# One outer branch around the overflow blocks, and expert weight loads issued in halves, in a two-layer hybrid encoder step with experts

## The chip, the cores and the metric

One core of one Trainium2 chip runs the whole program. The metric is the device time of one execution in microseconds, the median of several runs; lower is better.

## The reference

The program does one inference step of two layers for 256 prompt tokens and 32 sample tokens, 1024 wide, in float32. Layer 0 mixes with SSD and gated delta-rule heads, layer 1 with a gated linear recurrence. Each layer ends in a mixture of 32 experts, in 4 groups of 8, where every token goes to its two best experts of one group:

```python
def hier_moe(x, w_group, w_router, w_gate, w_up, w_down):
    ...
    expert = g_sel[:, None] * MOE_EXPERTS_PER_GROUP + top_i
    ...
    def expert_rows(args):
        xb, e = args
        hid = jax.nn.silu(xb @ w_gate[e]) * (xb @ w_up[e])
        return hid @ w_down[e]

def run_trunk(...):
    h = x
    for li in range(DEPTH):
        u = rms_norm(h, w['norm_mix'][li])
        ...
        h = h + mix
        ffn = hier_moe(rms_norm(h, w['norm_ffn'][li]), ...)
        h = h + ffn.astype(h.dtype)
    y = rms_norm(h, w['norm_final'])
```

The experts' weights are three matrices of 2 MB each (gate, up and down), 32 experts, 2 layers.

## The kernel before

All 288 tokens are done at once. In an expert stage every expert has 32 slots for tokens, and four experts make a quad, for which the tokens' rows are gathered, transposed (`turn`), multiplied expert by expert (`gate_up`, `turn_hidden`, `down`) and added back into h (`place` on PE, `add` on DVE). The SyncE queue issues the three 2 MB loads of each expert into one of three buffers, each as soon as PE is done with the expert that held it. Experts with more than 32 tokens need extra blocks: the program holds 5 quads of them per layer (`EXTRA_QUADS`) with a second set of semaphores, each under a condition on the number of extra blocks, which is read at run time. SyncE, GpSimd, ScalarE, VectorE and TensorE each carry their own copy of these conditions, at the end of each layer's expert stage and ahead of the next norm. In the profiled execution 64 experts' weights were loaded, 32 for each layer. After layer 0 the next norm, its transposes on PE and layer 1's projections follow; after layer 1 the last norm and the stores of y.

Of the kernel before, what the change touches and what calls it, by code (L numbers as in the profile page):

```python
# [10 lines left out]
TILES = 3  # L11
# [23 lines left out]
QUAD = P // SLOTS  # L35
# [3 lines left out]
BUFFERS = 3  # L39
# [35 lines left out]
def build(nc, ins, outs):  # L75
# [9 lines left out]
    with ctx:  # L85
# [236 lines left out]
        def loads_before(l, s):  # L322

            return l * len(range(s, EXPERTS, BUFFERS))
# [5 lines left out]
        def _(sp):  # L330
# [49 lines left out]
            def load_expert(s, e, free, signals):  # L380

                for buf, w, name, done in ((wgb, wg_dram, "wg", "gu_ps"), (wub, wu_dram, "wu", "gu_ps"),
                                           (wdb, wd_dram, "wd", "y_ps")):
                    if free is not None:
                        sp.wait_ge(S[done], free)
                    if name == "wd":
                        src, dst = w[bass.ds(e, 1)].rearrange("a p k f -> p (a k) f"), buf[s]
                    else:
                        src, dst = w[bass.ds(e, 1)].rearrange("a p f -> p (a f)"), buf[s].rearrange("p a b -> p (a b)")
                    sp.dma_start(dst, src).then_inc(signals[name], 16)  # L390

            slots = [{n: S[f"{n}{s}"] for n in ("wg", "wu", "wd")} for s in range(BUFFERS)]

# [5 lines left out]
            def moe_loads(l, next_loads):  # L399
                load_expert(1, l * EXPERTS + 1, None, slots[1])  # L400
                store_rows(l)
                for b in range(2, BUFFERS):
                    load_expert(b, l * EXPERTS + b, None, slots[b])

                for b in range(BUFFERS, EXPERTS):
                    load_expert(b % BUFFERS, l * EXPERTS + b, l * EXPERTS + b - BUFFERS + 1, slots[b % BUFFERS])
                sp.wait_ge(S["y_ps"], (l + 1) * EXPERTS - 2)
                next_loads()
                sp.wait_ge(S["y_ps"], (l + 1) * EXPERTS)
                count = sp.value_load(extra_e[0:1, l, EXTRA:EXTRA + 1], min_val=0, max_val=EXTRA)  # L410
                X = extra_signals[l]
                for c in range(EXTRA_QUADS):
                    with sp.If(count > QUAD * c):
                        for x in range(QUAD * c, QUAD * (c + 1)):
                            e = sp.value_load(extra_e[0:1, l, x:x + 1], min_val=0, max_val=2 * EXPERTS - 1)
                            load_expert(0, e, None, X)
                            sp.wait_ge(X["y_ps"], x + 1)


            sp.wait_ge(S["cat_ready"], 3)  # L420
# [33 lines left out]
        def _(pool):  # L454
# [32 lines left out]
            for l in range(2):  # L487

                pool.wait_ge(S["xn_stored"], 16 * TILES * (l + 1))
                pool.wait_ge(S["xnT_ps"], 6 * (2 * l + 2))  # L490
                nc.gpsimd.memset(xg, 0.0).then_inc(S["xg_zero"], 1)
                pool.wait_ge(S["xg_zero"], l + 1)
                pool.wait_ge(S["route_done"], 2 * l + 1)

                def gather(c, done):
                    nc.gpsimd.indirect_dma_start(
                        out=xg, out_offset=None, in_=xn_dram,
                        in_offset=bass.IndirectOffsetOnAxis(ap=gidx[:, c:c + 1], axis=0),
                        bounds_check=TOK - 1, oob_is_err=False).then_inc(done, 16)

                for c in range(QUADS):
                    if c:
                        pool.wait_ge(S["xg_T"], l * QUADS + c)
                    gather(c, S["xgathered"])
                X = extra_signals[l]
                count = pool.value_load(extra_e[0:1, l, EXTRA:EXTRA + 1], min_val=0, max_val=EXTRA)
                for c in range(EXTRA_QUADS):
                    with pool.If(count > QUAD * c):
                        if c:
                            pool.wait_ge(X["xg_T"], c)  # L510
                        else:
                            pool.wait_ge(S["xg_T"], (l + 1) * QUADS)
                        gather(QUADS + c, X["xgathered"])
                if l == 0:

                    for i in range(TILES):
                        L, c0 = LEN[i], AT[i]
                        pool.wait_ge(S["hg_ex"], i + 1)
                        nc.gpsimd.tensor_tensor(hK[i][:, :, 0:L], hk[:, :, c0:c0 + L], hEq[:, :, 0:L], ALU.mult)
                        nc.gpsimd.tensor_tensor(hQ[i][:, :, 0:L], hq[:, :, c0:c0 + L], hE[:, :, 0:L], ALU.mult  # L520
                                                ).then_inc(S["hg_in"], 1)
# [3 lines left out]
        def _(act):  # L525
# [131 lines left out]
            def moe_act(l):  # L657
# [25 lines left out]
                X = extra_signals[l]  # L683
                count = act.value_load(extra_e[0:1, l, EXTRA:EXTRA + 1], min_val=0, max_val=EXTRA)
                act.wait_ge(S["placed_ps"], 3 * (l + 1) * QUADS)
                for c in range(EXTRA_QUADS):
                    with act.If(count > QUAD * c):
                        for q in range(QUAD):
                            work(X, q, QUAD * c + q, 3 * c)

            moe_act(0)
            squares(2)
# [57 lines left out]
        def _(dve):  # L750
# [334 lines left out]
            def moe_dve(l):  # L1085
# [8 lines left out]
                def weigh(N, c):  # L1094
                    V.tensor_scalar(weight, tokens, slot_token[:, c:c + 1], slot_gate[:, c:c + 1],
                                    ALU.is_equal, ALU.mult).then_inc(N["weight_ready"], 1)
# [35 lines left out]
                X = extra_signals[l]  # L1132
                count = dve.value_load(extra_e[0:1, l, EXTRA:EXTRA + 1], min_val=0, max_val=EXTRA)
                dve.wait_ge(S["h_added"], before + 3)
                for c in range(EXTRA_QUADS):
                    with dve.If(count > QUAD * c):
                        weigh(X, QUADS + c)
                        xT_evac(X, c, xT[0])
                        for q in range(QUAD):
                            gated(X, QUAD * c + q)  # L1140
                        for t in range(TILES):
                            add(X, 3 * c, t)
                        dve.wait_ge(X["h_added"], 3 * c + 3)
                V.memset(none, 0.0).then_inc(S["h_ready"], TILES)

            norm(1)
# [91 lines left out]
        def _(pe):  # L1238
# [249 lines left out]
            def moe_pe(l):  # L1488
# [73 lines left out]
                for c in range(QUADS):  # L1562
                    n4 = l * QUADS + c
                    pe.wait_ge(S["xT_ready"], n4 + 1)
                    for q in range(QUAD):
                        b = QUAD * c + q
                        n, s = l * EXPERTS + b, b % BUFFERS
                        loaded = 16 * (loads_before(l, s) + b // BUFFERS + 1)
                        pe.wait_ge(S[f"wg{s}"], loaded)
                        pe.wait_ge(S[f"wu{s}"], loaded)  # L1570
                        gate_up(S, s, n, xT[c % 2], q)
                        if q == 0 and c:
                            pe.wait_ge(S["y_ready"], n)
                            pe.wait_ge(S["weight_ready"], n4)
                            place(S, 3 * n4 - 3, 0)
                        if q == 1 and c + 1 < QUADS:
                            pe.wait_ge(S["xgathered"], 16 * (n4 + 2))
                            turn(S)
                        turn_hidden(S, n)
                        if q == 0 and c:  # L1580
                            place(S, 3 * n4 - 3, 1)
                        pe.wait_ge(S[f"wd{s}"], loaded)
                        down(S, s, n)
                        if q == 0 and c:
                            place(S, 3 * n4 - 3, 2)
# [4 lines left out]
                    place(S, before, t, LAST_BANKS[t])  # L1590
                X = extra_signals[l]
                count = pe.value_load(extra_e[0:1, l, EXTRA:EXTRA + 1], min_val=0, max_val=EXTRA)
                for c in range(EXTRA_QUADS):
                    with pe.If(count > QUAD * c):
                        if c == 0:
                            pe.wait_ge(S["h_added"], before + 3)
                        pe.wait_ge(X["xgathered"], 16 * (c + 1))
                        turn(X)
                        pe.wait_ge(X["xT_ready"], c + 1)
                        for q in range(QUAD):  # L1600
                            x = QUAD * c + q
                            pe.wait_ge(X["wg"], 16 * (x + 1))
                            pe.wait_ge(X["wu"], 16 * (x + 1))
                            gate_up(X, 0, x, xT[0], q)
                            turn_hidden(X, x)
                            pe.wait_ge(X["wd"], 16 * (x + 1))
                            down(X, 0, x)
                        pe.wait_ge(X["y_ready"], QUAD * (c + 1))
                        pe.wait_ge(X["weight_ready"], c + 1)
                        for t in range(TILES):  # L1610
                            place(X, 3 * c, t)

            norm(1)
            moe_pe(0)
# [171 lines left out]
```

## Time and profile before

| | |
|---|---|
| time, median of 3 runs | 1888.39 us (1887.3 to 1893.02) |
| profiled execution, its own time | 1889.64 us |
| its span in the trace | 1887.8 us |
| PE busy | 1302.6 us, 69% |
| DVE, ACT busy | 476.5 us, 399.6 us |
| DMA queue q1 | 466.68 MB, 60.6% of 16 engines |
| chain that ended last | PE 48%, DMA 29%, DVE 9%, SyncE's queue 7%, issue 4% |

The span runs from the first to the last instruction of the profiled execution. The chain is followed back from the last instruction through what released each step, and its shares say which engine the time was spent on. "Issue" there is time in which an engine waited for nothing that the profile shows. A share of busy time is an average over stages with different limits, so a stage is read by its own window.

### The profile page before, as it was taken

To read this page: it belongs to the slowest core of one execution; us is meant where nothing else is said; L and a number is where in the kernel's file an instruction comes from. 1 tells how busy PE (TensorE), PEld (TensorE's weight loads), DVE (VectorE), ACT (ScalarE), POOL (GpSimd) and SP (SyncE) were. 2 spreads that over 40 slices of the span, in tenths; PEclk is the share of its full clock that TensorE was granted. 3 is DMA by queue.
4 is the path that set the end of the run, shared out by engine and by line. 5 is a ranking of instruction groups with operands and counts; after the bars stand their busy time and mean duration, and the time that the engine had idled before them with its cause. 6 is when DMAs were issued, how large, how long until landed. Compare 5 with 4: busy or idle time off the path is not lost.

```text
span 1887.8 us, 24401 instructions
## 1 busy us (share of the span) xinstructions
PE 1302.6 (69%) x10748; PEld 882.1 (47%) x10748; DVE 476.5 (25%) x843; ACT 399.6 (21%) x908; POOL 85.1 (5%) x59
## 2 busy tenths in 40 slices
PE   7999777687784755664666479897847565664663
PEld 5777556685434423332333257786434233332331
DVE  3541644542114101110111015841241011100111
ACT  3224204222300211111111213253202111111112
POOL 0000004321000000000000000100000000000000
PEclk9999958896795988887888779996859788878887
DMA  5331000000437999999999713103579999999993
GB/s 236 134 134 45 13 24 11 0 1 12 183 142 298 371 418 420 421 421 420 421 421 421 322 47 134 45 1 123 207 272 421 421 419 420 420 421 421 422 421 127
DMA packets 72546, 473.32 MB, mean 251 GB/s; under 512 B 5600, under 2 KB 15072, under 8 KB 53600
## 3 DMA queue, kind: packets, MB, share of 16 engines
q1 hardware_dynamic: 70112, 466.68, 60.6%
q0 software_dynamic: 2304, 4.72, 0.7%
q8 instruction: 104, 1.70, 0.4%
q14 instruction: 26, 0.21, 0.0%
HBM read 468.28 MB, written 6.77 MB: 252 GB/s over the span
## 4 chain that ended last, share of the span: by engine, by line
PE 48%; DMA 29%; DVE 9%; SPq 7%; issue 4%; ACT 3%; POOL 0%; DVEq 0%; ACTq 0%; POOLq 0%
DMA arena<-in_wu 24%; PE ps L1262 15%; PE ps L1526 8%; SPq L390 7%; PE ps L1476 5%; DVE arena L761 4%; DMA arena<-in_wg 4%; PE ps L1555 4%; PE ps L1545 1%; PE ps L1401 1%; PE ps L1633 1%; PE ps L1389 1%; DVE h L761 1%; PE ps L1397 1%; PE ps L1250 1%
## 5 line engine op out<-in xcount | busy, mean ns | idle before, releaser
L1262 PE MATMUL ps<-uT,arena 128*128 128x288 f32 x1216 | 302.9, 410 | 0.8 <-DVE uT L761 0.8
L1526 PE MATMUL ps<-arena,xn 128*32 128x256 f32 x2048 | 162.2, 485 | 163.5 <-issue 121.8
L1262 PEld LDWEIGHTS ps<-uT,arena 128*128 128x128 f32 x1216 | 232.0, 192 | 64.5 <-DVE uT L761 1.0
L1526 PE MATMUL ps<-arena,uT 128*32 128x256 f32 x2048 | 157.2, 474 | 122.5 <-issue 90.8
L761 DVE TENSOR_TENSOR uT<-uT,ps 64x256 f32<-64x256 f32 x64 | 27.2, 424 | 729.2 <-ACT uT L668 683.3
L1526 PEld LDWEIGHTS ps<-arena,xn 128*32 128x32 f32 x2048 | 91.2, 139 | 237.3 <-issue 221.3
L1526 PEld LDWEIGHTS ps<-arena,uT 128*32 128x32 f32 x2048 | 88.5, 136 | 192.2 <-issue 174.0
L1545 PE MATMUL ps<-arena,uT 128*32 128x256 f32 x2048 | 125.1, 384 | 21.8 <-issue 16.5
L677 ACT ACTIVATE xn<-ps 32x256 f32<-32x256 f32 x256 | 95.8, 374 | 199.4 <-PE ps L1545 107.0
L668 ACT ACTIVATE uT<-ps 64x256 f32<-64x256 f32 x64 | 24.0, 375 | 493.4 <-PE ps L1526 493.4
L1555 PE MATMUL ps<-xn,uT 128*128 128x512 f32 (+1 forms) x192 | 92.9, 609 | 18.9 <-DVE h L761 15.6
L761 DVE TENSOR_TENSOR arena<-arena 128x512 f32<-128x512 f32 (+7 forms) x115 | 87.0, 796 | 68.3 <-ACT arena L536 22.0
L761 DVE TENSOR_TENSOR h<-h,ps 128x1024 f32<-128x1024 f32 (+2 forms) x60 | 66.3, 1110 | 147.6 <-PE ps L1555 91.4
L1545 PEld LDWEIGHTS ps<-arena,uT 128*32 128x32 f32 x2048 | 69.5, 110 | 64.1 <-issue 31.2
L1476 PE MATMUL ps<-arena 128*128 128x512 f32 x192 | 87.9, 615 | 6.8 <-DMA arena<-in_w_out_ab 6.8
L1389 PE MATMUL ps<-arena 128*128 128x128 f32 (+1 forms) x304 | 39.7, 285 | 33.8 <-POOL arena L471 19.0
L1476 PEld LDWEIGHTS ps<-arena 128*128 128x128 f32 x192 | 37.6, 198 | 53.7 <-issue 53.1
L761 DVE TENSOR_TENSOR arena<-arena,ps 128x512 f32<-128x512 f32 (+3 forms) x78 | 48.1, 647 | 49.8 <-PE ps L1401 49.4
L1555 PEld LDWEIGHTS ps<-xn,uT 128*128 128x128 f32 (+1 forms) x192 | 28.7, 162 | 58.2 <-issue 33.8
L1250 PE MATMUL ps<-con,xn 128*128 128x128 f32 (+1 forms) x96 | 18.3, 371 | 51.6 <-DVE xn L772 32.0
L633 ACT ACTIVATE arena<-ps,beta 128x128 f32<-128x128 f32 (+1 forms) x152 | 39.4, 342 | 66.6 <-PE ps L1389 66.6
L1389 PEld LDWEIGHTS ps<-arena 128*128 128x128 f32 (+1 forms) x304 | 35.1, 195 | 37.7 <-issue 26.6
(276 smaller groups left out, 1283.5 us busy)
## 6 DMA issues: line engine op xcount, KB each, us to landing
arena<-in_wg SPq DMA_DIRECT2D x64, 2048.0 KB, 34.6
arena<-in_wu SPq DMA_DIRECT2D x64, 2048.0 KB, 31.2
arena<-in_wd SPq DMA_DIRECT2D x64, 2048.0 KB, 34.9
arena<-in_wA SPq DMA_DIRECT2D x11, 2048.0 KB, 7.6
arena<-in_wC SPq DMA_DIRECT2D x8, 2048.0 KB, 8.1
arena<-in_w_out_ab SPq DMA_DIRECT2D x4, 2048.0 KB, 10.2
arena<-in_w_out_c SPq DMA_DIRECT2D x2, 2048.0 KB, 11.7
xn_rows<-xn SPq DMA_DIRECT2D x4, 512.0 KB, 15.0
```

Source lines behind the costliest of these rows:

```text
L390: sp.dma_start(dst, src).then_inc(signals[name], 16)
L633: e_ = nc.scalar.activation(P8[0:L, hd, 0:L], bank(4 + f, 4, P)[0:L, j, 0:L], ACT.Copy, scale=beta[0:L, i, hd:hd + 1])
L668: nc.scalar.activation(sg[2 * SLOTS:], ps[0:2 * SLOTS, 2 + n % 2, 0:H2], ACT.Silu).then_inc(N["sg_ready"], 1)
L677: y_ = nc.scalar.activation(yb[SLOTS * q:SLOTS * (q + 1), 256 * g:256 * (g + 1)], ps[SLOTS * g:SLOTS * (g + 1), 5, 0:256], ACT.Copy)
L761: return V.tensor_tensor(out, a, b, op)
L1250: t_ = nc.tensor.transpose(bank(4 + k % 4, 4, P)[:, j, 0:L], xn[0:L, i, 4 * c + j::KD], ident[0:L, 0:L])
L1262: m_ = MM(ps[:, t % 4, 0:TOK], ring[s][:, k, (t % 4) * P:(t % 4 + 1) * P], uT[:, k, :], start=(k == 0), stop=(k == KD - 1))
L1389: m_ = MM(bank(4 + f, 4, P)[0:L, j, 0:L], Bm[k % 2][0:L, hd, 0:L], T8[0:L, hd, 0:L], start=True, stop=True)
L1476: MM(ps[:, 2 * i + n, :], src[:, k, AT[i]:AT[i] + P], w[:, c, 512 * n:512 * n + 512], start=(k == 0), stop=(k == 4 * groups - 1))
L1526: m_ = MM(ps[SLOTS * g:SLOTS * (g + 1), 2 + n % 2, 0:H2], x[:, k, SLOTS * q:SLOTS * (q + 1)], w[s][:, k, H2 * (g % 2):H2 * (g % 2 + 1)], s ...
L1545: m_ = MM(ps[SLOTS * g:SLOTS * (g + 1), 5, 0:n_], hidT[:, m, SLOTS * src:SLOTS * (src + 1)], wdb[s][:, k, n_ * g:n_ * (g + 1)], start=(k = ...
L1555: m_ = MM(ps[0:L, b + g, 0:n_], weight[:, AT[t]:AT[t] + L], yb[:, n_ * g:n_ * (g + 1)], start=True, stop=True)
```

## The change

Every load of an expert's matrix, 2 MB, is issued as two transfers of 1 MB. For gate and up each takes half of every partition's 16 KB row; for down each takes two of the four groups of rows. Both add to the same semaphore, and PE's waits count 32 for each load in place of 16. And on all five engines the five conditions on the extra blocks stand inside one more condition, that there is any extra block at all. The bodies of the conditions are the same. GpSimd's and ScalarE's edits, left out here, are of the same form as SyncE's.

```diff
@@ -385,9 +385,14 @@
                         sp.wait_ge(S[done], free)
                     if name == "wd":
                         src, dst = w[bass.ds(e, 1)].rearrange("a p k f -> p (a k) f"), buf[s]
+                        for part in range(2):
+                            sp.dma_start(dst[:, 2 * part:2 * part + 2], src[:, 2 * part:2 * part + 2]
+                                         ).then_inc(signals[name], 16)
                     else:
                         src, dst = w[bass.ds(e, 1)].rearrange("a p f -> p (a f)"), buf[s].rearrange("p a b -> p (a b)")
-                    sp.dma_start(dst, src).then_inc(signals[name], 16)
+                        for part in range(2):
+                            sp.dma_start(dst[:, 2048 * part:2048 * part + 2048], src[:, 2048 * part:2048 * part + 2048]
+                                         ).then_inc(signals[name], 16)
 
             slots = [{n: S[f"{n}{s}"] for n in ("wg", "wu", "wd")} for s in range(BUFFERS)]
 
@@ -409,12 +414,13 @@
                 sp.wait_ge(S["y_ps"], (l + 1) * EXPERTS)
                 count = sp.value_load(extra_e[0:1, l, EXTRA:EXTRA + 1], min_val=0, max_val=EXTRA)
                 X = extra_signals[l]
-                for c in range(EXTRA_QUADS):
-                    with sp.If(count > QUAD * c):
-                        for x in range(QUAD * c, QUAD * (c + 1)):
-                            e = sp.value_load(extra_e[0:1, l, x:x + 1], min_val=0, max_val=2 * EXPERTS - 1)
-                            load_expert(0, e, None, X)
-                            sp.wait_ge(X["y_ps"], x + 1)
+                with sp.If(count > 0):
+                    for c in range(EXTRA_QUADS):
+                        with sp.If(count > QUAD * c):
+                            for x in range(QUAD * c, QUAD * (c + 1)):
+                                e = sp.value_load(extra_e[0:1, l, x:x + 1], min_val=0, max_val=2 * EXPERTS - 1)
+                                load_expert(0, e, None, X)
+                                sp.wait_ge(X["y_ps"], x + 1)
 
 
             sp.wait_ge(S["cat_ready"], 3)
...
@@ -1132,15 +1140,16 @@
                 X = extra_signals[l]
                 count = dve.value_load(extra_e[0:1, l, EXTRA:EXTRA + 1], min_val=0, max_val=EXTRA)
                 dve.wait_ge(S["h_added"], before + 3)
-                for c in range(EXTRA_QUADS):
-                    with dve.If(count > QUAD * c):
-                        weigh(X, QUADS + c)
-                        xT_evac(X, c, xT[0])
-                        for q in range(QUAD):
-                            gated(X, QUAD * c + q)
-                        for t in range(TILES):
-                            add(X, 3 * c, t)
-                        dve.wait_ge(X["h_added"], 3 * c + 3)
+                with dve.If(count > 0):
+                    for c in range(EXTRA_QUADS):
+                        with dve.If(count > QUAD * c):
+                            weigh(X, QUADS + c)
+                            xT_evac(X, c, xT[0])
+                            for q in range(QUAD):
+                                gated(X, QUAD * c + q)
+                            for t in range(TILES):
+                                add(X, 3 * c, t)
+                            dve.wait_ge(X["h_added"], 3 * c + 3)
                 V.memset(none, 0.0).then_inc(S["h_ready"], TILES)
 
             norm(1)
@@ -1565,7 +1574,7 @@
                     for q in range(QUAD):
                         b = QUAD * c + q
                         n, s = l * EXPERTS + b, b % BUFFERS
-                        loaded = 16 * (loads_before(l, s) + b // BUFFERS + 1)
+                        loaded = 32 * (loads_before(l, s) + b // BUFFERS + 1)
                         pe.wait_ge(S[f"wg{s}"], loaded)
                         pe.wait_ge(S[f"wu{s}"], loaded)
                         gate_up(S, s, n, xT[c % 2], q)
@@ -1590,25 +1599,26 @@
                     place(S, before, t, LAST_BANKS[t])
                 X = extra_signals[l]
                 count = pe.value_load(extra_e[0:1, l, EXTRA:EXTRA + 1], min_val=0, max_val=EXTRA)
-                for c in range(EXTRA_QUADS):
-                    with pe.If(count > QUAD * c):
-                        if c == 0:
-                            pe.wait_ge(S["h_added"], before + 3)
-                        pe.wait_ge(X["xgathered"], 16 * (c + 1))
-                        turn(X)
-                        pe.wait_ge(X["xT_ready"], c + 1)
-                        for q in range(QUAD):
-                            x = QUAD * c + q
-                            pe.wait_ge(X["wg"], 16 * (x + 1))
-                            pe.wait_ge(X["wu"], 16 * (x + 1))
-                            gate_up(X, 0, x, xT[0], q)
-                            turn_hidden(X, x)
-                            pe.wait_ge(X["wd"], 16 * (x + 1))
-                            down(X, 0, x)
-                        pe.wait_ge(X["y_ready"], QUAD * (c + 1))
-                        pe.wait_ge(X["weight_ready"], c + 1)
-                        for t in range(TILES):
-                            place(X, 3 * c, t)
+                with pe.If(count > 0):
+                    for c in range(EXTRA_QUADS):
+                        with pe.If(count > QUAD * c):
+                            if c == 0:
+                                pe.wait_ge(S["h_added"], before + 3)
+                            pe.wait_ge(X["xgathered"], 16 * (c + 1))
+                            turn(X)
+                            pe.wait_ge(X["xT_ready"], c + 1)
+                            for q in range(QUAD):
+                                x = QUAD * c + q
+                                pe.wait_ge(X["wg"], 32 * (x + 1))
+                                pe.wait_ge(X["wu"], 32 * (x + 1))
+                                gate_up(X, 0, x, xT[0], q)
+                                turn_hidden(X, x)
+                                pe.wait_ge(X["wd"], 32 * (x + 1))
+                                down(X, 0, x)
+                            pe.wait_ge(X["y_ready"], QUAD * (c + 1))
+                            pe.wait_ge(X["weight_ready"], c + 1)
+                            for t in range(TILES):
+                                place(X, 3 * c, t)
 
             norm(1)
             moe_pe(0)
```

## Rows read from the trace of the kernel before

**Rows 1.** The page's DMA issues: operation and count, KB each, median us to landing.

```profile
arena<-in_wg SPq DMA_DIRECT2D x64, 2048.0 KB, 34.6
arena<-in_wu SPq DMA_DIRECT2D x64, 2048.0 KB, 31.2
```

**Rows 2.** Two windows: start:end, length, busy of each engine, PEclk, DMA share, GB/s.

```profile
900.00:1000.00 100.00, 58.86 (x665) 30.92 (x667) 12.98 (x16) 14.67 (x41) 0.99 (x1) 0.86 1.01 420
...
1600.00:1700.00 100.00, 60.45 (x654) 30.82 (x655) 10.63 (x14) 13.54 (x38) 0.99 (x1) 0.81 1.01 420
```

**Rows 3.** Timeline after layer 0's expert stage: start, length, instruction, idle before and releaser.

```profile
1079.77 0.07 DVE L1144 MEMSET rt<- 128x13 f32 x1 [1.43 <-issue]
...
1086.26 2.06 DVE L772 TENSOR_SCALAR xn<-h,rstd 128x1024 f32<-128x1024 f32 x3 [6.42 <-ACT rstd L536]
...
1096.67 4.69 PE L1250 MATMUL ps<-con,xn 128*128 128x128 f32 x24 [19.57 <-issue]
```

**Rows 4.** Two pieces of the chain after layer 1's expert stage: start, length, what.

```profile
1869.82 0.06 DVEq L1136
1869.88 0.15 issue
```

More of the change, by code:

```diff
@@ L506, in _ @@
                 count = pool.value_load(extra_e[0:1, l, EXTRA:EXTRA + 1], min_val=0, max_val=EXTRA)
-                for c in range(EXTRA_QUADS):
[L508 to L513, printed above, removed]
+                with pool.If(count > 0):
+                    for c in range(EXTRA_QUADS):
+                        with pool.If(count > QUAD * c):
+                            if c:
+                                pool.wait_ge(X["xg_T"], c)
+                            else:
+                                pool.wait_ge(S["xg_T"], (l + 1) * QUADS)
+                            gather(QUADS + c, X["xgathered"])
                 if l == 0:
@@ L685, in moe_act @@
                 act.wait_ge(S["placed_ps"], 3 * (l + 1) * QUADS)
-                for c in range(EXTRA_QUADS):
-                    with act.If(count > QUAD * c):
-                        for q in range(QUAD):
-                            work(X, q, QUAD * c + q, 3 * c)
+                with act.If(count > 0):
+                    for c in range(EXTRA_QUADS):
+                        with act.If(count > QUAD * c):
+                            for q in range(QUAD):
+                                work(X, q, QUAD * c + q, 3 * c)
             moe_act(0)
@@ L1134, in moe_dve @@
                 dve.wait_ge(S["h_added"], before + 3)
-                for c in range(EXTRA_QUADS):
-                    with dve.If(count > QUAD * c):
-                        weigh(X, QUADS + c)
-                        xT_evac(X, c, xT[0])
-                        for q in range(QUAD):
-                            gated(X, QUAD * c + q)
-                        for t in range(TILES):
-                            add(X, 3 * c, t)
-                        dve.wait_ge(X["h_added"], 3 * c + 3)
+                with dve.If(count > 0):
+                    for c in range(EXTRA_QUADS):
+                        with dve.If(count > QUAD * c):
[6 more added lines that the diff above has]
+                            dve.wait_ge(X["h_added"], 3 * c + 3)
                 V.memset(none, 0.0).then_inc(S["h_ready"], TILES)
@@ L1592, in moe_pe @@
                 count = pe.value_load(extra_e[0:1, l, EXTRA:EXTRA + 1], min_val=0, max_val=EXTRA)
-                for c in range(EXTRA_QUADS):
-                    with pe.If(count > QUAD * c):
-                        if c == 0:
-                            pe.wait_ge(S["h_added"], before + 3)
-                        pe.wait_ge(X["xgathered"], 16 * (c + 1))
-                        turn(X)
-                        pe.wait_ge(X["xT_ready"], c + 1)
-                        for q in range(QUAD):
-                            x = QUAD * c + q
-                            pe.wait_ge(X["wg"], 16 * (x + 1))
-                            pe.wait_ge(X["wu"], 16 * (x + 1))
-                            gate_up(X, 0, x, xT[0], q)
-                            turn_hidden(X, x)
-                            pe.wait_ge(X["wd"], 16 * (x + 1))
-                            down(X, 0, x)
-                        pe.wait_ge(X["y_ready"], QUAD * (c + 1))
-                        pe.wait_ge(X["weight_ready"], c + 1)
-                        for t in range(TILES):
-                            place(X, 3 * c, t)
+                with pe.If(count > 0):
+                    for c in range(EXTRA_QUADS):
+                        with pe.If(count > QUAD * c):
[4 more added lines that the diff above has]
+                            pe.wait_ge(X["xT_ready"], c + 1)
+                            for q in range(QUAD):
+                                x = QUAD * c + q
[9 more added lines that the diff above has]
+                                place(X, 3 * c, t)
             norm(1)
```

## The prediction

> Two separate things are changed, so I price them apart.
>
> The loads. In the stretches where experts stream, the DMA engines are the limit: their share is 1.01 and they move 420 GB/s while PE is busy about 60% [rows 2]. An expert of 6.3 MB thus takes 15 us, and PE waits for the last byte either way, since the new counts ask for both halves. Bytes and order stay the same; issues double. Each 2 MB load now takes 31 to 35 us from issue to landing [rows 1], so several lie queued and a longer issue cannot starve the engines. What remains is a fixed cost of each added transfer. No row isolates it; a share of 1.01 leaves no visible gap between transfers, so my estimate is 0 to 1% of some 900 us of streaming, 0 to 9 us. I take 3 us lost.
>
> The branches. After layer 0's last placing, DVE walks five untaken branches before its memset, 1.43 us [rows 3]. PE walks its own five and starts the next transposes only at 1096.66, 19.57 us after its last matmul, although the last xn was written at 1088.32. The releaser is "issue", nothing waited for; about 3.9 us per skipped block. The first xn tile was ready after the first of three DVE scalings of 2.06 us together, near 1086.95. With one branch PE is ready near 1081 and waits for xn instead: 9.7 us gained. DVE itself comes about 1 us earlier, which ACT and everything after follow. The projections behind are PE's, so this reaches the end. After layer 1 PE does no more; only DVE's five short steps, each 0.06 us and 0.13 to 0.17 us of issue [rows 4], are on the chain: about 0.8 us.
>
> Sum: 9.7 + 1 + 0.8 - 3 = 8.5 us gained of 1888.4, so 1880.
>
> The strongest way to the other side: 1 MB transfers run 2% below the rate of 2 MB ones over about 900 us of streaming, 18 us lost against 11.5 gained, giving 1895 us.
>
> I predict 1880 us, range 1868 to 1893; chances 0.62 faster by over 0.3%, 0.24 within 0.3%, 0.14 slower.

## The result and the profile after

The changed kernel takes 1882.04 us (median of 12 runs, 1876.47 to 1888.63), the kernel before 1888.51 us in the same comparison (12 runs, 1885.47 to 1893.02). The ratio is 0.9967, 95% interval 0.9954 to 0.998: about 6.5 us faster, a third of a per cent. The profiled execution after was the fastest of its twelve, 1876.47 us with a span of 1874.6 us, so the spans of the two profiled executions differ by 13.2 us, more than the medians do. Part of that lies ahead of the experts and varies from run to run: layer 0's first expert began at 613.00 us before and at 608.53 after, and between 610.50 and 615.51 us in the profiled executions of five experiments below. So the parts are read each by itself.

The page after, its DMA issues (columns as in [rows 1]):

```profile
arena<-in_wg SPq DMA_DIRECT2D x128, 1024.0 KB, 22.2
arena<-in_wu SPq DMA_DIRECT2D x128, 1024.0 KB, 22.2
```

Windows of the streaming stretches after, the counterparts of [rows 2]:

```profile
900.00:1000.00 100.00, 57.28 (x672) 30.64 (x676) 12.11 (x16) 14.43 (x40) 0.99 (x1) 0.87 1.02 416
...
1600.00:1700.00 100.00, 63.55 (x714) 34.25 (x706) 13.41 (x17) 15.09 (x42) 1.98 (x2) 0.84 1.02 417
```

The DMA engines are as full as before, yet move 416 to 417 GB/s where they moved 420. Loads are issued less far ahead, 22.2 us before landing and not 31 to 35, but the engines never run dry.

The timeline after layer 0's expert stage, after, the counterpart of [rows 3]:

```profile
1079.58 0.07 DVE L1153 MEMSET rt<- 128x13 f32 x1 [0.67 <-DVE h L769]
...
1086.07 2.07 DVE L780 TENSOR_SCALAR xn<-h,rstd 128x1024 f32<-128x1024 f32 x3 [6.42 <-ACT rstd L543]
...
1086.88 4.46 PE L1259 MATMUL ps<-con,xn 128*128 128x128 f32 x24 [9.21 <-DVE xn L780]
```

PE's idle time in front of its transposes fell from 19.57 to 9.21 us, and what ends it is now the first tile of xn, no longer "issue". DVE's wait before the memset fell from 1.43 to 0.67 us. The whole gap runs from PE's last placing matmuls to its first projection matmuls, before:

```profile
1071.56 5.53 PE L1555 MATMUL ps<-xn,uT 128*128 128x512 f32 x12 [1.64 <-ACT xn L677]
...
1101.74 23.58 PE L1262 MATMUL ps<-uT,arena 128*128 128x288 f32 x89 [0.38 <-DVE uT L761]
```

and after:

```profile
1072.13 5.53 PE L1564 MATMUL ps<-xn,uT 128*128 128x512 f32 x12 [1.64 <-ACT xn L684]
...
1091.73 0.51 PE L1271 MATMUL ps<-uT,arena 128*128 128x288 f32 x1 [0.38 <-DVE uT L769]
```

From the end of the first line to the start of the second that is 24.6 us before and 14.1 after.

The branches themselves have rows in the view of a source line. A branch here is the test of one condition; where the condition is false, as in all of these, the engine jumps over the block. A unit's name ending in q is its sequencer, which reads the instructions. The columns are unit, instruction, count, shortest/median/longest in ns, first and last start in us. Before, on PE, in layer 0 and then in layer 1, and on DVE and SyncE over the whole span:

```profile
L1594 PEldq COMPARE_BRANCH  x5: 4242/4861/5164, 1072.5 to 1091.9; - x5
L1594 PEldq COMPARE_BRANCH  x5: 3395/4944/5420, 1863.7 to 1882.0; - x5
L1136 DVEq COMPARE_BRANCH  x10: 56/56/72, 1078.4 to 1870.6; - x10
L413 SPq COMPARE_BRANCH  x10: 45/45/50, 1070.8 to 1864.5; - x10
```

After, on PE, both layers:

```profile
L1602 PEldq COMPARE_BRANCH  x2: 3382/3584/3787, 1073.0 to 1855.6; - x2
```

The same comparison costs 45 to 72 ns on SyncE and DVE and 3.4 to 5.4 us on PE, whose skipped blocks hold hundreds of matmuls each. PE took 24 us to walk over five of them, from 1072.5 us to its transposes at 1096.66. The walk began while PE's queued matmuls still ran, which is why only 19.57 us showed as idle.

The DMA queue that brings instructions (packets, MB, share of 16 engines) moved less over the whole program, before and then after:

```profile
q8 instruction: 104, 1.70, 0.4%
```

```profile
q8 instruction: 89, 1.46, 0.3%
```

Layer 1 has the same walk at its end. The waits of SyncE on its last instruction, the end of the program (columns: engine and line, what was waited for, us in total, times, longest), before:

```profile
SPq L85 <- PEq L85: 3.3, 1, 3.3
SPq L85 <- DMA out_y_s<-xn: 2.9, 1, 2.9
```

and after:

```profile
SPq L85 <- DMA out_y_s<-xn: 1.8, 1, 1.8
SPq L85 <- PEq L85: 0.2, 1, 0.2
```

Before, the last store of y had landed and SyncE waited 3.3 us more for PE. PE had nothing left to compute; it was still walking over the five blocks. PE's drain, one of its last two instructions, before and then after (columns as for the branches):

```profile
L85 PEldq DRAIN  x1: 66/66/66, 1887.5 to 1887.5; - x1
```

```profile
L85 PEldq DRAIN  x1: 1403/1403/1403, 1859.0 to 1859.0; - x1
```

The spans end at 1887.8 and 1874.6 us, so before it was PE that closed the program, after the stores of y. PE's last matmuls in the chain (start us, us, what), before and then after:

```profile
1862.99 5.55 PE ps L1555 x12
```

```profile
1854.83 5.55 PE ps L1564 x12
```

Before, the drain began 19 us after these had ended; after the change it began 1.4 us ahead of their end. From their end to the end of the span it is 19.3 us before and 14.2 after.

From these two traces my theory before the experiments was: the branches gain 10.6 us after layer 0 and 5.0 us at the end, 15.6 together, and the split loads lose 7 to 9. The rivals: the split is free; another engine's branches carry a good part; and, inside the loss, a cost per added transfer against a cost of the smaller packets.

### The profile page after: what moved, and what is told of

Its sections match the earlier page's. It is cut to its first block, busy times and chain, and to the rows that moved or that the text cites. A ratio compares the mean times of both kernels' runs of the same rounds, so it can differ in the third digit from the quotient of the medians.

```text
span 1874.6 us, 24553 instructions
## 1 busy us (share of the span) xinstructions
PE 1301.3 (69%) x10748; PEld 876.9 (47%) x10748; DVE 477.0 (25%) x843; ACT 400.1 (21%) x908; POOL 85.2 (5%) x59
## 4 chain that ended last, share of the span: by engine, by line
PE 42%; DMA 22%; SPq 19%; DVE 9%; issue 4%; ACT 3%; POOL 0%; DVEq 0%; ACTq 0%; POOLq 0%
PE ps L1271 15%; SPq L394 13%; DMA arena<-in_wu 13%; DMA arena<-in_wg 8%; PE ps L1535 6%; SPq L389 6%; PE ps L1485 5%; DVE arena L769 5%; PE ps L1410 1%; PE ps L1643 1%; PE ps L1398 1%; PE ps L1406 1%; PE ps L1259 1%; PE ps L1308 1%; PE ps L1501 1%
## 5 line engine op out<-in xcount | busy, mean ns | idle before, releaser
L1535 PE MATMUL ps<-arena,xn 128*32 128x256 f32 x2048 | 169.1, 501 | 163.9 <-issue 117.3
L1564 PE MATMUL ps<-xn,uT 128*128 128x512 f32 (+1 forms) x192 | 92.9, 609 | 18.9 <-DVE h L769 15.6
L1543 PE MATMUL ps<-con,uT 64*128 64x64 f32 x128 | 21.5, 248 | 38.9 <-DVE uT L769 38.9
## 6 DMA issues: line engine op xcount, KB each, us to landing
arena<-in_wg SPq DMA_DIRECT2D x128, 1024.0 KB, 22.2
arena<-in_wu SPq DMA_DIRECT2D x128, 1024.0 KB, 22.2
```

What stands on the lines that cost most here:

```text
L1535: m_ = MM(ps[SLOTS * g:SLOTS * (g + 1), 2 + n % 2, 0:H2], x[:, k, SLOTS * q:SLOTS * (q + 1)], w[s][:, k, H2 * (g % 2):H2 * (g % 2 + 1)], s ...
L1564: m_ = MM(ps[0:L, b + g, 0:n_], weight[:, AT[t]:AT[t] + L], yb[:, n_ * g:n_ * (g + 1)], start=True, stop=True)
```

## The experiments

### The branch alone

```diff
-                        for part in range(2):
-                            sp.dma_start(dst[:, 2048 * part:2048 * part + 2048], src[:, 2048 * part:2048 * part + 2048]
-                                         ).then_inc(signals[name], 16)
+                    sp.dma_start(dst, src).then_inc(signals[name], 16)
```

Against the changed kernel; the down load and PE's counts go back as well (left out here).

> The outer branch on all five engines, every load whole again (2 MB). My theory: the branch alone gains more than the whole change did. PE's first transposes after layer 0 come 10.6 us earlier and the end of the span, which was PE's walk through its untaken branches, 5.0 us earlier: 15.6 us together, so about 1873 us, with the saturated windows back at 420 to 421 GB/s. Rival: halving the loads cost nothing and the difference between the median and the traced execution is run to run variation; then the time is 1882 us, as with the full change.

Measured: 1872.14 us (6 runs) against 1888.14 for the kernel before (15 runs), ratio 0.9926, interval 0.9904 to 0.9947: 16.0 us gained. A window of its streaming:

```profile
800.00:900.00 100.00, 58.63 (x679) 30.72 (x671) 9.41 (x13) 13.54 (x38) 0.99 (x1) 0.83 1.01 421
```

The sum of the two gaps, 15.6 us, is borne out, and the split is not free.

### The split alone

```diff
-                    sp.dma_start(dst, src).then_inc(signals[name], 16)
+                        for part in range(2):
+                            sp.dma_start(dst[:, 2048 * part:2048 * part + 2048], src[:, 2048 * part:2048 * part + 2048]
+                                         ).then_inc(signals[name], 16)
```

Against the kernel before; the down load and PE's counts likewise.

> Every expert load in two halves, the branches as before. My theory: the saturated windows fall from 420.5 to 416.5 GB/s (1%), which over some 900 us of streaming costs 7 to 9 us: about 1896 us; the 19.6 us in front of PE's transposes and PE as the last engine of the span stay. Rival: the split is free and the time is 1888 to 1889 us.

Measured: 1896.16 us (7 runs) against 1888.14, ratio 1.0052, interval 1.0033 to 1.0071: 8.0 us lost. A window of its streaming, and its timeline and SyncE's last waits, which show both old gaps:

```profile
900.00:1000.00 100.00, 57.50 (x661) 30.13 (x660) 13.28 (x17) 14.68 (x41) 0.99 (x1) 0.88 1.02 416
```

```profile
1099.43 4.44 PE L1255 MATMUL ps<-con,xn 128*128 128x128 f32 x24 [19.54 <-issue]
```

```profile
SPq L85 <- PEq L85: 3.2, 1, 3.2
```

The parts add up: 16.0 gained less 8.0 lost is 8.0, against the 6.5 measured for both together, within the intervals.

### The branch on PE alone

```diff
+                with pe.If(count > 0):
                     for c in range(EXTRA_QUADS):
                         with pe.If(count > QUAD * c):
```

Against the kernel before; the whole block below is indented with it. The other four engines keep their five conditions, the loads are whole.

> The outer branch on PE alone, the other four engines and the loads as before. My theory: PE's walk is nearly all of it. PE then has one branch of 3.4 to 3.8 us in place of five of 3.4 to 5.4 us, 9.7 us come back after layer 0 and 4 to 4.4 us at the end; DVE keeps its five short steps, 1 us and 0.8 us. About 1875 us, 1 to 2 us above the branch on all engines. Rival: DVE's or SyncE's walk carries a good part; then the time is 1880 us or more.

Measured: 1875.43 us (7 runs) against 1888.14, ratio 0.9939, interval 0.9919 to 0.9959: 12.7 of the 16.0 us. PE's idle time in front of the transposes is gone with DVE's five steps still there:

```profile
1082.26 0.07 DVE L1144 MEMSET rt<- 128x13 f32 x1 [1.43 <-issue]
...
1089.56 4.70 PE L1250 MATMUL ps<-con,xn 128*128 128x128 f32 x24 [9.98 <-DVE xn L772]
```

PE's walk is most of it. By the medians the other engines' branches are worth 3.3 us, more than the 1 to 2 expected, but the two groups of runs overlap (1871.69 to 1876.70 us with the branch on all engines, 1873.11 to 1880.55 here). The traces give less: from PE's last matmul of layer 0's stage to the projections 14.3 us with the branch everywhere and 15.0 here, from its last matmul to the end of the span 14.3 and 15.0. That is 1.5 us together, close to DVE's share as expected.

### Halves by rows in place of columns

```diff
-                            sp.dma_start(dst[:, 2048 * part:2048 * part + 2048], src[:, 2048 * part:2048 * part + 2048]
+                            sp.dma_start(dst[64 * part:64 * part + 64], src[64 * part:64 * part + 64]
```

Against the changed kernel, gate and up only; each transfer now brings 64 partitions their whole 16 KB rows.

> The full change, but gate and up loads are halved by partitions (64 whole rows of 16 KB each) and not by columns (128 rows of 8 KB), so the number of transfers is that of the change and the large packets are those of before. If the cost is one of each added transfer, the windows stay at 416 to 417 GB/s and the time at 1882 us. If it is one of the smaller packets, the windows return to 420 to 421 GB/s and the time falls to about 1873 to 1876 us.

Measured: 2672.58 to 2762.18 us (4 runs), over 40% longer than the kernel before, which neither reading allowed for. A window of its streaming:

```profile
900.00:1000.00 100.00, 35.71 (x342) 16.52 (x334) 6.49 (x8) 7.96 (x22) 0.99 (x1) 0.65 1.02 210
```

The DMA engines are full at half the rate. Halving by partitions brings in an effect far larger than the one looked for, so the run decides nothing between transfers and packets. Why it is so slow was not followed.

### Many transfers with the packets of before

```diff
-                    sp.dma_start(dst, src).then_inc(signals[name], 16)
+                        for part in range(4):
+                            sp.dma_start(dst[:, part:part + 1], src[:, part:part + 1]).then_inc(signals[name], 16)
+                    else:
+                        ...
+                        sp.dma_start(dst, src).then_inc(signals[name], 16)
```

Against the kernel with the branch alone: the down load in four, gate and up whole; PE's counts for down are four times as high.

> The outer branch everywhere, gate and up loads whole, each down load in four transfers of 0.5 MB: as many added transfers as in the change (192), and all packets of the sizes of before (16 KB gate and up, 4 KB down). If the cost is one of each added transfer (16 more small packets each), the saturated windows show 416 to 417 GB/s and the time is that of the full change, 1880 to 1882 us. If it comes from halved gate and up packets, the windows show 420 to 421 GB/s and the time is that of the branch alone, 1872 us.

Measured: 1874.91 us (4 runs) against 1886.98 (13 runs), ratio 0.9937, interval 0.9916 to 0.9957. That is 3 us above the 1872 expected, with an interval that overlaps that of the branch alone, so the time by itself is not sharp; the rate is. Its window and its DMA queue (packets, MB, share of 16 engines), then the queue of the kernel before:

```profile
900.00:1000.00 100.00, 60.32 (x682) 31.52 (x674) 13.40 (x17) 15.08 (x42) 0.99 (x1) 0.86 1.01 420
```

```profile
q1 hardware_dynamic: 73184, 466.69, 61.1%
```

```profile
q1 hardware_dynamic: 70112, 466.68, 60.6%
```

There are 3,072 packets more than before, 16 for each of the 192 added transfers, and the rate is the old one.

### Few transfers with smaller packets

```diff
-    wg_dram = ins["wg"].rearrange("l e (p k) f -> (l e) p (k f)", p=P)
+    wg_dram = ins["wg"].rearrange("l e (h p k) f -> (l e) p h (k f)", h=2, p=P)
...
-                        t_ = nc.tensor.transpose(bank(0, KD, P, n=2)[:, k, :], xg[:, k::KD], ident)
+                        t_ = nc.tensor.transpose(bank(0, KD, P, n=2)[:, k, :],
+                                                xg[:, 512 * (k // 4):512 * (k // 4 + 1)][:, k % 4::4], ident)
```

Against the kernel with the branch alone; up likewise, and the norm's weights are laid out to match.

> The outer branch everywhere, every load one transfer of 2 MB, but the rows of gate and up are dealt to the partitions in another order, so that each partition gets two pieces of 8 KB from different places (the gathered tokens are transposed in the matching order): packets as small as in the change, no added transfer. If packets of half the size cost the time, the saturated windows show 416 to 417 GB/s and the time is 1880 to 1882 us. If it is the number of transfers, the windows stay at 420 to 421 GB/s and the time at 1872 us.

Measured: 1880.5 us (10 runs) against 1886.98, ratio 0.9969, interval 0.9957 to 0.9982, with this window and queue:

```profile
900.00:1000.00 100.00, 62.21 (x710) 32.89 (x702) 13.40 (x17) 14.55 (x41) 0.99 (x1) 0.86 1.02 416
```

```profile
q1 hardware_dynamic: 86496, 466.69, 61.5%
```

There are 16,384 packets more than before and no added transfer, and the rate is that of the change. The halved packets of gate and up are the cost. This run also changes the order in which memory is read: a partition's two 8 KB pieces lie 1 MB apart, where in the change they lie side by side. That both orders give 416 GB/s speaks against the order as the cause; no run separates it further.

The chain of work shows it more sharply than the rates. Two of its pieces in layer 0 are the first and the last expert's gate and up matmuls (start us, us, what), before:

```profile
613.00 5.73 PE ps L1526 x64
...
1060.94 5.34 PE ps L1526 x64
```

after:

```profile
608.53 5.46 PE ps L1535 x64
...
1060.29 6.55 PE ps L1535 x64
```

with down loads in four:

```profile
615.14 5.62 PE ps L1532 x64
...
1063.02 5.26 PE ps L1532 x64
```

with whole loads in 8 KB pieces:

```profile
613.96 5.64 PE ps L1533 x64
...
1066.70 6.25 PE ps L1533 x64
```

From the first start to the last that is 447.94 us before, 451.76 after, 447.88 with more transfers and the old packets, 452.74 with the small packets alone. The other three kernels fall in with these: 447.86 with the branch alone, 447.92 with the branch on PE alone, 452.00 with the split alone. Layer 1 gives the same two groups, 447.63 to 448.22 us with the old packets and 452.12 to 452.81 with the small ones.

## Why the prediction was right, and which of its steps failed

Forecast: 1880 us, as 9.7 us gained by PE and 1 us by DVE after layer 0, 0.8 us after layer 1, and 3 us lost to the loads, 8.5 us gained in all. Measured: 1882.04 against 1888.51 us, 6.5 us gained. The total came out close by luck: the gain was put at 11.5 us where the branches alone gave 16.0, and the loss at 3 us where the split alone gave 8.0, so two misses of 4.5 and 5 us nearly cancelled.

The main cause of the gain: at the end of each expert stage TensorE (PE) jumped over five skipped blocks, one after another, at 3.4 to 5.4 us each, and now makes one jump of 3.4 to 3.8 us. With the outer branch alone, on all engines and with whole loads, the kernel took 1872.14 us against 1888.14, and with it on TensorE alone 1875.43 us. The main cause of what was given back: gate and up loads go in 8 KB packets in place of 16 KB ones, at 416 to 417 GB/s in place of 420 to 421. With the loads in halves and the branches as before the kernel took 1896.16 us against 1888.14.

- **The gap after layer 0: right.** The prediction said that PE's 19.57 us of "issue" in front of the next transposes was its own walk, that one branch would end before the first tile of xn, and that 9.7 us of PE and about 1 us of DVE would come back. The idle time fell to 9.21 us and is ended by xn; DVE's wait fell by 0.76 us. From the end of PE's last matmul of the stage to its first projection matmul it was 24.6 us before (1077.11 to 1101.74) and 14.1 after (1077.68 to 1091.73), 10.6 gained. One size in it was too low: a jump was put at 3.9 us by dividing the idle time by five, and took 4.2 to 5.2 us in the branch rows, since the walk began 4.6 us before the idle time did. It cost the forecast nothing, because one jump is over long before xn is ready either way. The Trainium skill, page "Runtime: NRT & Kernel Launch", section "Instruction fetch mechanics", says that a taken branch to a target outside the instruction pages held on the engine waits for a DMA fetch of the target page. The trace agrees: from the start of PE's walk to its transposes the instruction queue carried 9 packets, 0.15 MB, before (1072 to 1097 us), and 2 after (1072.9 to 1087 us), while DVE and SyncE, with short blocks, took 45 to 72 ns for each condition. Over the whole program that queue carried 104 packets before and with the loads alone changed, and 89 after and with the outer condition on TensorE alone, about two fewer for each of the eight jumps saved. That a jump's time is the wait for these packets is not shown beyond that.
- **The end of the program: wrong.** The step that failed is "After layer 1 PE does no more", with 0.8 us for DVE alone. PE computes no more, but its instruction stream has to end before the program does, and its second walk ended last: the branches ran from 1863.7 us, its drain came at 1887.5, and SyncE waited 3.3 us for PE after the last store of y had landed. From the end of PE's last matmul to the end of the span it was 19.3 us before and 14.2 after: 5.0 us gained, not 0.8. The forecast 0.8 is in it, since DVE's wait fell from 1.04 to 0.30 us. With the outer branch on TensorE alone the stretch was 15.0 us, so TensorE's part is 4.3: the 3.3 us of waiting, and some 1.1 us by which SyncE's wait for the last store fell, from 2.9 to 1.8 us, also in that run. Why the store landed sooner is not shown. The chain of work that the prediction read ends with DVE's last write, and the 6.8 us from there to the end of the span were not asked about.
- **The loads, that they are the limit and do not run dry: right.** The DMA share is 1.01 to 1.02 on both sides. Loads are issued 22.2 us ahead of landing in place of 31 to 35, still more than the 15 us that one expert takes.
- **The loads, what the split costs: wrong in kind and in size.** The step that failed is "a fixed cost of each added transfer", taken as 3 us. The split alone lost 8.0 us, and the transfers themselves are not it. With each down load in four transfers and gate and up whole, which adds as many transfers as the change (192) and keeps the packets of before, the streaming of layer 0 took 447.88 us from the first expert to the last against 447.94 before, while with no added transfer and gate and up in 8 KB packets it took 452.74 us, and with the change 451.76. Layer 1 went from 448.04 to 452.12 us with the change, so the two layers together lost 3.8 + 4.1 = 7.9 us. "Bytes and order stay the same" was true and not enough. The Trainium skill, page "DMA: Bandwidth & Descriptors", section "Why small descriptors are slow (HBM only)", gives each packet a fixed overhead inside the engine. The trace agrees in direction, for packets far larger than the page's example: an estimate from 7.9 us of lost streaming and 16,384 added gate and up packets, 1,024 for each of 16 engines, is 8 ns for each packet.
- **The other side.** The strongest way to a slower kernel was put as a rate 2% lower, 18 us lost, and 1895 us. The rate did fall, but by 1% (420 to 421 down to 416 to 417 GB/s) and 8 us; without the outer branch that alone gave 1896.16 us, and with it the branches outweighed it.

## What to carry to other kernels

Ask of every engine when its own instruction stream ends, not only when its last work does: a jump over a large skipped block cost TensorE microseconds here, stands in the profile as "issue" or as nothing at all, and can hold both the next stage and the end of the program. Put rare blocks behind one outer condition on the engine whose skipped code is long; on the others it was worth little here, 1.5 us by the traces and 3.3 by the medians. When a stretch is bound by DMA, count packets beside bytes and transfers, and split a load only so that its contiguous pieces stay whole and every transfer still reaches all 128 partitions: down in four transfers of 128 partitions was free, while gate and up halved by partitions, with their 16 KB rows whole, ran at half the rate.

## What the runs showed of the hardware that was not expected

- A jump of TensorE over a skipped block of four experts took 3.4 to 5.4 us, one of SyncE over its own copy 45 to 50 ns. One jump over all five blocks at once took no more than one over a single block, 3.4 to 3.8 us in the changed kernel and up to 4.3 in the other kernels with the outer branch, so the cost here was per jump and not per length.
- The end of the program waited for TensorE's instructions and not only for its work: its five jumps ended 3.3 us after the last store of y had landed.
- Added transfers were free on a full queue: each down load as four transfers of 0.5 MB in place of one of 2 MB kept 420 to 421 GB/s. Packets of 8 KB in place of 16 KB for gate and up cost 1% of the rate.
- Halving a 2 MB load by partitions, 64 rows of 16 KB in each transfer, halved the rate, to 210 to 229 GB/s with the engines full, and the kernel took 2672.58 to 2762.18 us. The Trainium skill, page "DMA: Bandwidth & Descriptors", section "Rules for kernel authors", says of two transfers to disjoint partition halves that they serialize over the same 16 engines and are not worth it; here it was far worse than that: 210 to 229 GB/s against 420 with whole loads on the same full engines, and the measurement decides. The cause of that stays open.
